# The squares of the centred retention rows taken ahead of the large copy of turned probabilities

### What does this kernel compute?

```python
def head_group_norm(t):
    mu = jnp.mean(t, axis=-1, keepdims=True)
    var = jnp.mean(jnp.square(t - mu), axis=-1, keepdims=True)
    return (t - mu) * lax.rsqrt(var + LN_EPS)

def hybrid_mixer(h, w_in, conv_w, w_out, rel_bias):
    proj = h @ w_in
    ...
    y_ret = merge_heads(head_group_norm(retention(q_r, k_r, v_r))) * jax.nn.silu(rg.astype(F32))
    y_moba = merge_heads(moba_attention(split_heads(mq, MOBA_HEADS).astype(F32),
                                        split_heads(mk, MOBA_HEADS).astype(F32),
                                        split_heads(mv, MOBA_HEADS).astype(F32), rel_bias))
    y_conv = cb.astype(F32) * causal_dwconv(cc.astype(F32) * ch.astype(F32), conv_w.astype(F32))
    cat = jnp.concatenate([y_ret, y_moba, y_conv], axis=-1).astype(h.dtype)
    return cat @ w_out
```

### What does the change do?

In the program of ScalarE, in each of the two mixer layers, the wait for the centred rows and the squaring (L1473, L1474) move ahead of the copy of the sixteen turned probability tiles (L1471). The small copy before them (L1470) stays in its place, and no instruction is added or taken away.

```diff
                 act.wait_ge(m_turned, n + 1)
                 nc.scalar.activation(probT2[:, 16:18, :].rearrange("p j q -> p (j q)"), psum[:, 0, 0:SEQ], ACT.Copy)
+                act.wait_ge(ret_centered, n + 1)
+                nc.scalar.activation(t1[:, :, RW:2 * RW], psum[:, 2:4, 0:RW], ACT.Square).then_inc(ret_squared, 1)
                 nc.scalar.activation(probT2[:, 0:16, :].rearrange("p j q -> p (j q)"), flat[:, 4 * BANK:],
                                      ACT.Copy).then_inc(m_pt, 1)
-                act.wait_ge(ret_centered, n + 1)
-                nc.scalar.activation(t1[:, :, RW:2 * RW], psum[:, 2:4, 0:RW], ACT.Square).then_inc(ret_squared, 1)
                 ahead(c + 14, LEAD)
```

### What did one profiled run look like?

One profiled execution on the slowest core, in us unless ns is written; L12 is line 12 of the kernel. 1 busy time (PEld: TensorE's weight loads), 2 busy tenths in 40 slices (PEclk: granted clock), 3 DMA queues, 4 the chain that ended last, 5 costly groups with the idle time before them and its releaser, 6 DMA issues.

```text
span 1469.2 us, 22214 instructions
## 1 busy us (share of the span) xinstructions
PE 1432.5 (98%) x9070; PEld 1279.6 (87%) x9070; DVE 647.7 (44%) x1346; ACT 713.2 (49%) x920; POOL 1058.5 (72%) x262
## 2 busy tenths in 40 slices
PE   7899999999999999999999999999999999999997
PEld 6788888889999999888888889898888898898885
DVE  5545555034233222265550345566650566456613
ACT  6775555345444444555553445535453346345540
POOL 5366988966566656769889668758889577588891
PEclk9999999999999999999999999999999999999999
DMA  7475555545665555455555465345565555355560
GB/s 227 157 282 191 184 190 183 200 174 185 191 197 162 190 182 170 167 187 177 201 178 195 172 254 184 115 172 190 183 210 207 216 191 173 115 203 199 179 222 29
DMA packets 64670, 271.19 MB, mean 185 GB/s; under 512 B 6122, under 2 KB 28832, under 8 KB 37953
## 3 DMA queue, kind: packets, MB, share of 16 engines
q1 hardware_dynamic: 39596, 242.22, 47.7%
q10 hardware_dynamic: 24981, 27.61, 5.7%
HBM read 268.68 MB, written 8.21 MB: 188 GB/s over the span
## 4 chain that ended last, share of the span: by engine, by line
PE 91%; DVE 5%; ACT 2%; issue 1%; DMA 0%; SPq 0%; DVEq 0%; ACTq 0%
PE psum L449 87%; PE psum L618 1%; PE psum L881 1%; PE psum L527 0%; DMA h<-x 0%; ACT prob L1288 0%; DVE prob L1780 0%; DVE newton L1526 0%; DVE psum L1685 0%; DVE psum L1695 0%; ACT xt_both L1089 0%; DVE nmax L1782 0%; DVE xt_both L1610 0%; DVE rstd L1529 0%; ACT probT L1294 0%
## 5 line engine op out<-in xcount | busy, mean ns | idle before, releaser
L441 POOL TENSOR_TENSOR w_lo<-raw,w_hi 128x2048 fp32r<-128x2048 f32 (+2 forms) x248 | 1045.2, 4229 | 370.7 <-ACT w_hi L1071 370.4
L1071 ACT ACTIVATE w_hi<-raw 128x2048 fp32r<-128x2048 f32 (+2 forms) x248 | 432.7, 1754 | 146.1 <-DMA raw<-w_tail 89.7
L449 PE MATMUL psum<-xt_both,w_hi 128*128 128x512 f32 (+1 forms) x2272 | 497.1, 341 | 0.8 <-DVE dqk L1828 0.8
L449 PEld LDWEIGHTS psum<-xt_both,w_hi 128*128 128x128 f32 x2272 | 382.3, 190 | 41.1 <-issue 1.3
L449 PE MATMUL psum<-xt_both,w_lo 128*128 128x256 f32 x1728 | 318.9, 282 | 0.0
L449 PE MATMUL psum<-w_hi,xt_both 128*128 128x256 f32 (+3 forms) x1328 | 316.4, 328 | 1.5 <-DVE xt_both L1610 1.4
L449 PEld LDWEIGHTS psum<-xt_both,w_lo 128*128 128x128 f32 x1728 | 265.7, 191 | 11.6
L449 PEld LDWEIGHTS psum<-w_hi,xt_both 128*128 128x128 f32 x1328 | 229.0, 190 | 17.2 <-issue 2.6
L449 PE MATMUL psum<-w_lo,xt_both 128*128 128x256 f32 (+3 forms) x664 | 210.9, 325 | 0.0
L449 PEld LDWEIGHTS psum<-w_lo,xt_both 128*128 128x128 f32 x664 | 126.0, 190 | 7.0
L1159 ACT ACTIVATE lanes<-lanes 128x256 f32<-128x256 f32 x88 | 36.8, 418 | 166.6 <-DVE lanes L1647 107.8
(11 more groups left out here) (212 smaller groups left out, 1335.5 us busy)
## 6 DMA issues: line engine op xcount, KB each, us to landing
raw<-w_tail SPq DMA_DIRECT2D x156, 1024.0 KB, 4.9
raw<-w_dil SPq DMA_DIRECT2D x24, 1024.0 KB, 4.9
raw<-w_mix SPq DMA_DIRECT2D x24, 1024.0 KB, 4.8
raw<-w_dil SPq DMA_DIRECT2D x16, 576.0 KB, 3.7
bias_tiles<-bias_rows ACTq DMA_DIRECT2D x1, 6912.0 KB
gbuf<-gain_rows ACTq DMA_DIRECT2D x12, 512.0 KB, 5.3
dbias<-bias_tiles ACTq DMA_DIRECT2D x16, 384.0 KB, 6.1
raw<-w_dil SPq DMA_DIRECT2D x8, 384.0 KB, 4.5
```

What stands on the lines that cost most here:

```text
L441: nc.gpsimd.tensor_tensor(w_lo[:, s, 0:width], raw[:, s, 0:width], w_hi[:, s, 0:width].bitcast(F32), ALU.subtract).then_inc(lo_split, 1)
L449: return nc.tensor.matmul(dst, lhsT, rhs, start=start, stop=stop)
L1071: nc.scalar.activation(w_hi[:, s, 0:width], raw[:, s, 0:width], ACT.Copy).then_inc(hi_split, 1)
```

### How fast was the old version?

| | us |
|---|---|
| median of 3 runs | 1471.67 (1469.43 to 1472.69) |
| the profiled execution, its own time | 1471.05 |
| span of the profiled execution | 1469.2 |
| TensorE matmul busy | 1432.5 (98%) |
| GpSimd busy | 1058.5 (72%) |
| ScalarE busy | 713.2 (49%) |
| VectorE busy | 647.7 (44%) |

### What was predicted before the run?

The prediction took TensorE, busy for 98% of the span, as the bound. From 1471.67 us it subtracted 3.5 us for the closed gaps and 0.8 us for the clock, giving 1467.4 us, range 1465.2 to 1469.8.

### Faster or slower?

New time over old: 0.9964, so close to no change.

| | before | after |
|---|---|---|
| median of 6 executions, us | 1470.44 (1469.10 to 1472.69) | 1466.17 (1465.74 to 1466.61) |
| profiled execution, its own time, us | 1471.05 | 1466.61 |
| its span, us | 1469.2 | 1464.8 |
| TensorE matmul busy, us | 1432.5 | 1431.7 |

The ratio after to before is 0.9964, with a 95% interval of 0.9954 to 0.9974: the kernel became faster by 0.36%. The quotient of the two medians alone is 0.9971, a gain of 0.29%, which lies inside the interval. Not only the middle moved. The six executions of before lie 3.6 us apart, those of after 0.9 us.

What follows compares the result with a forecast made beforehand.

Steps and rivals of the forecast that it cites:

- The chain moves forward by 1.76 us: VectorE's normalisation chain, each mixer layer: squares start at 931.80, not 933.56; TensorE's 2.0 us gap nearly closes, 3.5 us altogether.
- The projection could start 0.23 us behind the end of the value sums: TensorE's output projection: could start at 939.85 instead of 941.61, after the product before it ends at 939.62.
- The push of the large copy costs nothing: ScalarE's large copy: delayed about 0.8 us, ending near 934.5, before the product reading it starts at 937.16; no cost.
- ScalarE's weight splits behind the copy stay where they are: ScalarE after the squares and copy: the pair finishes at the same time, so the splits stay ahead of TensorE.
- the fall of the clock may vanish or come elsewhere: Behind the second mixer layer's gap: granted clock 0.66 over 5 us loses about 1.7 us; half counted, 0.8 us.
- The sum: Whole kernel: 1471.67 us less 3.5 us for the gaps and 0.8 us for the clock gives 1467.4 us.
- the forecast gain of 4.3 us: Whole kernel: 3.5 us from the two closed gaps plus 0.8 us from the granted clock.
- the strongest way to a slower kernel: Moved work meets three more clock falls of 1.7 us, only 3.5 us gained: about 1473.3 us; slower by over 0.2%: 0.03.

### Why was the prediction right in its mechanism and off in one size?

The main cause of the measured 0.36% is the end of VectorE's normalisation chain. It sets when TensorE may begin the output projection, and it waited for ScalarE's squares behind a copy that nobody needed yet. With the squares first, TensorE's wait there fell from 2.00 to 0.23 us in one mixer layer and from 2.00 to 0.22 us in the other, and with the wait the falls of the granted clock behind it went away. With the new order kept but the chain held back on VectorE by about 1.7 us per layer, the wait was 1.95 us again and the kernel took 1471.37 us, a ratio of 0.9996 to the kernel before.

The steps of the prediction, each with what the runs showed:

- The chain moves forward by 1.76 us and nearly the whole gap closes, 3.5 us for both layers. In the trace it moved by 1.77 us per layer. Right.
- The projection could start 0.23 us behind the end of the value sums. 0.23 us of wait was measured. Right.
- The push of the large copy costs nothing. The copy ended 2.8 us before the product that reads it. Right.
- ScalarE's weight splits behind the copy stay where they are and are ahead of TensorE. No wait of TensorE for a split came in there, and in the first mixer layer the pair of splits started at 935.01 against 934.25, later by no more than the 0.77 us by which that execution was late from its beginning. Right.
- Without the gap the fall of the clock may vanish or come elsewhere, so half of it, 0.8 us, was counted. This is the step that missed, in its size. The fall vanished whole: in the two profiled executions it cost 1.63 us, and it did not turn up elsewhere. Cut into windows of 5 us, the profile of the changed kernel shows 1.00 from 20 us to the end of TensorE's work. With the whole 1.6 us the same sum gives 1471.67 - 3.5 - 1.6 = 1466.6 us, beside the measured 1466.17; with half it gave 1467.4, which is 1.2 us too high.
- Under that step lay a second error: the prediction priced one fall, the one that the profile of before showed in the second layer. Each of the two gaps can have one. Of 35 executions of the kernel before on another occasion, 8 lie near 1469.7, 8 near 1471.1 and 19 near 1473.2 us, steps of 1.4 and 2.1 us. The profiled executions support reading the first two groups as none and one fall. Those with one fall took 1471.05 and 1471.66 us with both gaps open and 1469.88 us with one; those without a fall took 1470.05 us with both gaps filled, 1468.14 us with one gap closed and 1466.61 us with both closed. That the third group has two falls is an inference, as no execution of it was profiled.
- The sum started from a median of three executions, 1471.67 us, which was one draw from such a mixture: six executions gave 1470.44, and the 35 gave 1472.74. The median of six lies between an execution of 1469.43 and one of 1471.45, where none stands. That the forecast gain of 4.3 us equals the difference of the six-run medians, 4.27 us, is therefore in part chance.
- As the strongest way to a slower kernel the prediction named three more falls of 1.7 us. None came: all six executions of after lie within 0.9 us.

How the gain divides depends on the execution. Against one of before with no fall it is the idle time alone, 2 x 1.77 = 3.5 us by the waits; each fall that before had adds about 1.6 us. The times give a little less for the idle time: the three fastest of the six executions of before (median 1469.21), read as free of falls, lie 3.0 us above the median of after. Executions of one group differ by about as much as the 0.5 us between the two figures, so the runs do not tell which is closer. Against one with two falls the waits and the falls make about 6.8 us. The changed kernel was not timed beside the 35 executions, so this last figure is an estimate from the waits and the fall of the trace.

### What carries over to other kernels?

Where one engine has two independent operations ready at the same instant, follow each result to its reader: here the 1.88 us copy had 2.8 us to spare even when delayed, and the 0.82 us squaring had none, so the squaring goes first. A wait of TensorE may cost more than its length, so look at the granted clock in the window behind it, in more than one execution. When the times of a kernel stand in separate groups, as here 1.4 and 2.1 us apart, a median of three tells little, and profiles of executions from different groups can show what parts them.

### What did the runs show of the hardware?

The granted clock fell behind idle gaps of TensorE of only 2.0 us, and not every time: behind the gap of the first mixer layer the profile of before showed 1.00 and that of the kernel with only the second layer changed 0.66, with the same 2.00 us of wait. The six profiles hold six open gaps of 1.95 to 2.00 us; a fall came behind three of them, and none where the wait was 0.22 or 0.23 us or the gap was filled with products. From 20 us of the span to the end of TensorE's work no other window of 5 us shows less than 1.00, and no other wait of TensorE there is longer than 1.4 us. The fall did not come in the gap itself: in all three the projection began at the full pace, and the slow pairs came 1.0 to 1.5 us later. That it depends on the gap is shown by the filled gap, where 11 executions in a row stayed within 1.2 us; what decides whether a given gap brings a fall was not tried.

In the fall the pairs of 512-column matmuls started about 0.85 us apart in place of 0.46, nearly twice. The granted clock from 1247.84 to 1250.40 us in the profile of before is 0.50, the lower of the two levels, 1.2 GHz in place of 2.4; the 0.66 of a window of 5 us is a mixture of both. The Trainium skill gives in "TensorE: Matmul & The Clock Gate", section "What's actually happening", these two states of the clock gate, and says that the gate is set by how busy the array has recently been. The trace agrees with both, by the spacing of 0.85 against 0.46 us and by the filled gap.
